# Two transformer blocks on one core: the order of the high and the low product in odd PSUM banks

## The chip, the cores and the metric

The kernel runs on one core of a Trainium2 chip. The metric is the device time of one execution in microseconds; the time before is the median of 3 runs, 2604.29 us (2602.85 to 2604.52).

## The reference

The input is one sequence of 256 tokens with 2048 features (fp32), and a context of 256 tokens. Two blocks are applied in turn, and everything is computed in fp32:

```python
def reference(...):
    x = first_block(x, c, ctx, c_ctx, w_mod, ...)     # modulated norm, MLA + neighbourhood attention + Fourier mixing,
    return second_block(x, norm_mix_g_2, w_in_2, ...) # then a conv FFN; sliding-window + stick-breaking attention, SwiGLU FFN

def conv_ffn(h, w_up, conv_w, conv_b, w_down):
    u = h @ w_up                                       # 2048 -> 2 x 5632
    ...
    return (jax.nn.silu(gate) * val) @ w_down          # 5632 -> 2048

def swiglu(h, w_in, w_down):
    gate, up = jnp.split(h @ w_in, 2, axis=-1)
    return (jax.nn.silu(gate) * up) @ w_down
```

Most of the arithmetic is weight matrices times 256 tokens: the projections into the attention branches and out of them, and the two feed-forward networks.

## The kernel before

All weights come in one stream of chunks of 128 x 1024 fp32 (512 KB), loaded by SyncE into a ring. TensorE multiplies in fp32r, which keeps fewer bits than fp32, so each operand is split in two: ScalarE copies a chunk to its high part (`split_hi`, L424), VectorE subtracts that from the chunk for the low part (`split_lo`, L437). Activations are kept as high and low parts too, side by side: `pair[:, kt, 0]` is the high part of k-tile kt (128 features x 256 tokens), `pair[:, kt, 1]` the low part, `hid` and `oq` likewise. A product then is high x high + high x low + low x high. There are three forms of it:

- `features` (L477): the weights are the stationary operand, the output has features as its partitions and fills one PSUM bank of 512 columns. High weights are multiplied with both parts of the activation in one matmul of 512 columns (columns 0 to 255 get high x high, 256 to 511 high x low), and low weights with the high part in one of 256 columns, added to columns 256 to 511. VectorE later adds the two halves of the bank.
- `three` (L487) and `tokens` (L493): three matmuls of equal size each.

`features` is what the change touches. In a tile's first k-tile (`first`) the matmul of 512 columns comes first, since it clears the bank, at L482, and then the one of 256 at L483. In all later ones the matmul of 256 columns comes first (L484), then that of 512 (L485).

`group` (L462) runs over a number of chunks. For every chunk it waits until the low part is there, for every k-tile in it calls `jobs`, and lets the last matmul of the chunk free the chunk's buffer (`weights_used`), for which ScalarE waits before it splits the chunk four places on. `wide` (L2107) is the usual `jobs`: for one k-tile it goes over four output tiles m = 0 to 3, each with its own 128 columns of weights and its own bank, the banks being 0 to 3 or 4 to 7, in the "out" projection also 3 to 6 or 7, 0, 1, 2. So the bank changes with every pair of matmuls, and its parity alternates. The groups of k-tiles are: "up" and "up2" 22 groups of 16 k-tiles each, "down" 4 of 44, "out" 3 of 16, "out2" 4 of 16, "qa" 2, "qkb" 4 of 16, "bra" 4 of 8. "kva" has two banks in this form and two in the `tokens` form with 256 columns, and the gates take two banks a k-tile over four k-tiles a chunk, with attention work in between. Three ends run column by column instead: in the last four k-tiles of "out" (L2136 on), of "down" and of "out2" (`by_column`, L503) all four k-tiles of one bank follow each other, then the next bank. The final "down2" uses the `tokens` form.

TensorE's order is written out by hand, in the order of the calls. There is no planner.

Of the kernel before, what the change touches and what calls it, by code (L numbers as in the profile page):

```python
# [208 lines left out]
def two_blocks(nc, stream, cvec_d, c_bc_d, vecs_d, xc_d, x_d, rpb, w_fnet, base_tab, rope_tab, dft_tab, na_mask,  # L209
               stick_tab, dist_tab, g_bc_d, out_d):  # L210
    ctx = ExitStack()
    with ctx:
# [264 lines left out]
        def features(e, bank, whi, wlo, act, first, last):  # L477

            out = ps[:, bank, :]
            both_ = act.rearrange("p s t -> p (s t)")  # L480
            if first:
                e.matmul(out, whi, both_, start=True, stop=False)  # L482
                return e.matmul(out[:, T:2 * T], wlo, act[:, 0, :], start=False, stop=False)  # L483
            e.matmul(out[:, T:2 * T], wlo, act[:, 0, :], start=False, stop=False)  # L484
            return e.matmul(out, whi, both_, start=False, stop=last)  # L485
# [17 lines left out]
        def by_column(e, c, banks, act, kt0):  # L503

            e.wait_ge(lo_ready, c + 2)
            for m in range(4):
                for k in range(4):
                    ch = c + k // 2
                    r = features(e, banks[m], split_view(hi, ch, 2, GW)[:, k % 2, tok(m)],
                                 split_view(lo, ch, 2, GW)[:, k % 2, tok(m)], act(kt0 + k), False, k == 3)  # L510
                    if m == 3 and k == 1:
                        r.then_inc(weights_used, 1)
                r.then_inc(column_done if m < 3 else weights_used, 1)
# [1253 lines left out]
        def _(e):  # L1767
# [339 lines left out]
            def wide(banks, act, n=4):  # L2107

                def jobs(kt, whi, wlo, first_, last):
                    for m in range(n):  # L2110
                        r = features(e, banks[m], whi[:, m * P:(m + 1) * P], wlo[:, m * P:(m + 1) * P], act(kt), first_, last)
                    return r
                return jobs
# [23 lines left out]
            for m in range(4):  # L2137
                for k in range(4):
                    r = features(e, 3 + m, split_view(hi, c + k // 2, 2, GW)[:, k % 2, tok(m)],
                                 split_view(lo, c + k // 2, 2, GW)[:, k % 2, tok(m)], po(KT - 4 + k), False, k == 3)  # L2140
                    if m == 3 and k == 1:
                        r.then_inc(weights_used, 1)
                r.then_inc(column_done if m < 3 else weights_used, 1)
# [420 lines left out]
```

## Time and profile before

| what | value |
|---|---|
| median of 3 runs | 2604.29 us |
| profiled execution, its own time | 2603.8 us |
| its span, first to last instruction | 2602.0 us |
| matmuls, weight loads | 14852 each |
| PE busy | 2577.6 us, 99% |
| VectorE busy | 1763.6 us, 68% |
| ScalarE busy | 1217.2 us, 47% |
| `features` stretch, first to last start | 444.2 to 2350.3 us |

The page gives busy time by engine, the span in 40 slices, the chain of work that ended last, and the costliest groups of instructions. PE is TensorE's matmuls, PEld its weight loads, which overlap them. The duration recorded for a matmul runs from its start until its end, and the next one starts before that end, so the distance between two starts has to be taken from the timeline. In a view of stretches, the number in brackets counts all matmuls under way in the stretch, those that had started shortly before it too.

### The profile page before, as it was taken

What the parts mean: (1) busy time and instruction counts of PE and PEld (TensorE: products, weight loads), DVE (VectorE), ACT (ScalarE), POOL (GpSimd) and SP (SyncE); (2) the same over time, 40 slices, a digit from 0 to 9 for tenths busy, and PEclk for the clock granted to TensorE, in tenths of its full rate; (3) what the DMA queues carried; (4) which work ended last, traced back from release to release, by engine and by line L of the source; (5) the groups of instructions that cost most, each with busy time, mean ns of one, the idle gap of its engine ahead of it and who ended that gap; (6) DMA issues with size and microseconds to landing.
All of it is one profiled execution on the core that took longest, in us unless ns stands there. A gap on an engine that the chain in (4) does not pass through costs nothing.

```text
span 2602.0 us, 36329 instructions
## 1 busy us (share of the span) xinstructions
PE 2577.6 (99%) x14852; PEld 2213.3 (85%) x14852; DVE 1763.6 (68%) x2432; ACT 1217.2 (47%) x1602; POOL 33.3 (1%) x30
## 2 busy tenths in 40 slices
PE   8999999999999999999999999999999999999998
PEld 5788778888888888888888888899888888888887
DVE  3377977888888877555656677676766666665444
ACT  4442444455555555444433555545544444444443
POOL 2100000000000000000000000000000000000000
PEclk9999999999999999999999999999999999999999
DMA  9887975677777655555555544465555555555554
GB/s 392 352 311 267 335 245 177 215 250 233 240 235 240 206 192 184 195 187 193 183 190 188 170 138 138 154 194 189 189 189 190 190 189 192 187 188 199 194 192 139
DMA packets 151414, 548.72 MB, mean 211 GB/s; under 512 B 16976, under 2 KB 18896, under 8 KB 150352
## 3 DMA queue, kind: packets, MB, share of 16 engines
q1 hardware_dynamic: 148464, 540.34, 61.8%
q10 hardware_dynamic: 2784, 6.06, 0.8%
q8 instruction: 117, 1.92, 0.3%
q14 instruction: 49, 0.40, 0.0%
HBM read 543.72 MB, written 2.10 MB: 210 GB/s over the span
## 4 chain that ended last, share of the span: by engine, by line
PE 95%; DVE 3%; DMA 1%; ACT 1%; issue 0%; ACTq 0%; SPq 0%; DVEq 0%
PE ps L485 42%; PE ps L484 21%; PE ps L497 5%; PE ps L496 5%; PE ps L495 5%; PE ps L489 3%; PE ps L490 3%; PE ps L491 3%; PE ps L482 3%; PE ps L483 1%; PE ps L1783 1%; DVE raw L448 1%; PE ps L2005 1%; DVE lo L437 1%; PE ps L1974 1%; DMA xc<-in_xc 0%
## 5 line engine op out<-in xcount | busy, mean ns | idle before, releaser
L437 DVE TENSOR_TENSOR lo<-raw,hi 128x1024 fp32r<-128x1024 f32 x815 | 993.6, 1224 | 713.4 <-ACT hi L424 711.4
L485 PE MATMUL ps<-pair,hi 128*128 128x512 f32 x3994 | 1390.8, 392 | 0.0
L424 ACT ACTIVATE hi<-raw 128x1024 fp32r<-128x1024 f32 x815 | 860.5, 1059 | 1055.2 <-PE ps L485 763.9
L484 PE MATMUL ps<-pair,lo 128*128 128x256 f32 x3994 | 1120.3, 280 | 0.1
L485 PEld LDWEIGHTS ps<-pair,hi 128*128 128x128 f32 x3994 | 750.4, 188 | 161.0
L484 PEld LDWEIGHTS ps<-pair,lo 128*128 128x128 f32 x3994 | 750.1, 188 | 6.3 <-issue 2.7
L485 PE MATMUL ps<-hid,hi 128*128 128x512 f32 x688 | 238.7, 392 | 0.0
L484 PE MATMUL ps<-hid,lo 128*128 128x256 f32 x688 | 192.4, 280 | 0.0
L1332 DVE TENSOR_REDUCE tmp<-ps 128x256 f32<-128x512 f32 x244 | 165.8, 684 | 0.4
L448 DVE CUSTOM_DVE_ANT_0 raw<-raw,c_bc 128x1024 f32<-128x1024 f32 x128 | 153.1, 1220 | 0.4 <-DMA raw<-in_stream 0.4
L485 PEld LDWEIGHTS ps<-hid,hi 128*128 128x128 f32 x688 | 129.2, 188 | 28.3
L495 PE MATMUL ps<-hi,hid 128*128 128x512 f32 x352 | 137.3, 390 | 0.0
L496 PE MATMUL ps<-lo,hid 128*128 128x512 f32 x352 | 137.1, 389 | 0.0
L497 PE MATMUL ps<-hi,hid 128*128 128x512 f32 x352 | 137.1, 389 | 0.0
L484 PEld LDWEIGHTS ps<-hid,lo 128*128 128x128 f32 x688 | 129.2, 188 | 0.2
L482 PE MATMUL ps<-pair,hi 128*128 128x512 f32 x262 | 95.8, 398 | 1.4 <-DVE pair L648 1.4
L489 PE MATMUL ps<-both,hi 128*128 128x512 f32 (+1 forms) x272 | 96.0, 353 | 0.6 <-DVE both L1178 0.4
L491 PE MATMUL ps<-both,lo 128*128 128x512 f32 (+1 forms) x272 | 93.2, 343 | 0.0
L490 PE MATMUL ps<-both,hi 128*128 128x512 f32 (+1 forms) x272 | 93.1, 342 | 0.0
L495 PEld LDWEIGHTS ps<-hi,hid 128*128 128x128 f32 x352 | 66.1, 188 | 13.8 <-DVE lo L437 0.2
L497 PEld LDWEIGHTS ps<-hi,hid 128*128 128x128 f32 x352 | 66.1, 188 | 13.7
L496 PEld LDWEIGHTS ps<-lo,hid 128*128 128x128 f32 x352 | 66.1, 188 | 13.5
(360 smaller groups left out, 2577.0 us busy)
## 6 DMA issues: line engine op xcount, KB each, us to landing
raw<-in_stream SPq DMA_DIRECT2D x983, 512.0 KB, 4.2
raw_deep<-in_stream SPq DMA_DIRECT2D x31, 512.0 KB, 9.3
xc<-in_xc SPq DMA_DIRECT2D x4, 1024.0 KB, 8.2
x<-in_x ACTq DMA_DIRECT2D x1, 2048.0 KB, 8.9
c_bc<-in_c_bc SPq DMA_DIRECT2D x1, 1024.0 KB, 6.2
bias<-in_rpb ACTq DMA_DIRECT2D x4, 256.0 KB, 4.6
g_bc<-in_g_bc ACTq DMA_DIRECT2D x1, 1024.0 KB, 4.8
out<-out_sb SPq DMA_DIRECT2D x4, 256.0 KB, 2.7
```

The source lines that it names most:

```text
L424: e.activation(hi[:, c % R, :], raw_of(p), ACT.Copy).then_inc(hi_ready, 1)
L437: e.tensor_tensor(lo[:, c % R, :], raw_of(p), hi[:, c % R, :].bitcast(F32), ALU.subtract)\
L448: e.tensor_tensor_reduce(out=raw_of(p), in0=raw_of(p), in1=c_bc[:, (i % 2) * CH:(i % 2 + 1) * CH], scale=1.0, scalar=0.0, op0=ALU.mult, op ...
L482: e.matmul(out, whi, both_, start=True, stop=False)
L484: e.matmul(out[:, T:2 * T], wlo, act[:, 0, :], start=False, stop=False)
L485: return e.matmul(out, whi, both_, start=False, stop=last)
L489: e.matmul(out, whi, ahi, start=first, stop=False, skip_group_check=True)
L490: e.matmul(out, whi, alo, start=False, stop=False, skip_group_check=True)
L491: return e.matmul(out, wlo, ahi, start=False, stop=last, skip_group_check=True)
L495: e.matmul(out, alo, whi, start=first, stop=False)
L496: e.matmul(out, ahi, wlo, start=False, stop=False)
L497: return e.matmul(out, ahi, whi, start=False, stop=last)
```

## The change

In an odd bank a pair that is neither the tile's first nor its last now runs the matmul of 512 columns first and the one of 256 second, as the first pair of a tile always did. Even banks, the first pair and the last pair are as before. The operands, the sums and all semaphores stay.

```diff
             out = ps[:, bank, :]
             both_ = act.rearrange("p s t -> p (s t)")
-            if first:
-                e.matmul(out, whi, both_, start=True, stop=False)
+            if first or (bank % 2 and not last):
+                e.matmul(out, whi, both_, start=first, stop=False)
                 return e.matmul(out[:, T:2 * T], wlo, act[:, 0, :], start=False, stop=False)
             e.matmul(out[:, T:2 * T], wlo, act[:, 0, :], start=False, stop=False)
             return e.matmul(out, whi, both_, start=False, stop=last)
```

## Rows read from the trace of the kernel before

**Rows 1.** The page: busy times, slices of the clock, the chain, the groups.
```profile
PE 2577.6 (99%) x14852; PEld 2213.3 (85%) x14852; DVE 1763.6 (68%) x2432; ACT 1217.2 (47%) x1602; POOL 33.3 (1%) x30
...
PEclk9999999999999999999999999999999999999999
...
PE ps L485 42%; PE ps L484 21%; PE ps L497 5%; PE ps L496 5%; PE ps L495 5%; PE ps L489 3%; PE ps L490 3%; PE ps L491 3%; PE ps L482 3%; PE ps L483 1%; PE ps L1783 1%; DVE raw L448 1%; PE ps L2005 1%; DVE lo L437 1%; PE ps L1974 1%; DMA xc<-in_xc 0%
...
L485 PE MATMUL ps<-pair,hi 128*128 128x512 f32 x3994 | 1390.8, 392 | 0.0
...
L484 PE MATMUL ps<-pair,lo 128*128 128x256 f32 x3994 | 1120.3, 280 | 0.1
L485 PEld LDWEIGHTS ps<-pair,hi 128*128 128x128 f32 x3994 | 750.4, 188 | 161.0
```

**Rows 2.** Waits of PE, longest in total first: us, times, longest.
```profile
PE ps L1829 <- ACT sqx_home L736: 8.0, 2, 7.6
PE ps L482 <- DVE pair L648: 1.4, 1, 1.4
PE ps L1829 <- ACT sq_acc L736: 1.4, 1, 1.4
```

**Rows 3.** Timeline of PE over the start of an "up" group: start, duration, instruction.
```profile
672.93 0.28 PE L484 MATMUL ps<-pair,lo 128*128 128x256 f32 x1
673.04 0.39 PE L485 MATMUL ps<-pair,hi 128*128 128x512 f32 x1
673.27 0.39 PE L482 MATMUL ps<-pair,hi 128*128 128x512 f32 x1
673.50 0.28 PE L483 MATMUL ps<-pair,lo 128*128 128x256 f32 x1
...
674.54 0.28 PE L483 MATMUL ps<-pair,lo 128*128 128x256 f32 x1
674.66 0.28 PE L484 MATMUL ps<-pair,lo 128*128 128x256 f32 x1
674.78 0.39 PE L485 MATMUL ps<-pair,hi 128*128 128x512 f32 x1
```

**Rows 4.** Timeline, first matmul of the third up group, the first and the fourth down group.
```profile
562.30 0.39 PE L482 MATMUL ps<-pair,hi 128*128 128x512 f32 x1
...
1006.17 0.39 PE L482 MATMUL ps<-hid,hi 128*128 128x512 f32 x1
...
1189.23 0.39 PE L482 MATMUL ps<-hid,hi 128*128 128x512 f32 x1
```

**Rows 5.** Stretches: three of 512 columns, of 256, last stage (512 columns).
```profile
135.00:187.00 52.00, 52.00 (x224) 1.00 0.80 309
...
1728.00:1772.00 44.00, 44.00 (x377) 1.00 0.56 179
2400.00:2590.00 190.00, 190.00 (x840) 1.00 0.53 177
```

**Rows 6.** Timeline of PE in "kva": one period of ten, and the next one's start.
```profile
1298.26 0.28 PE L484 MATMUL ps<-pair,lo 128*128 128x256 f32 x1
...
1299.68 0.28 PE L484 MATMUL ps<-pair,lo 128*128 128x256 f32 x1
...
1301.10 0.28 PE L484 MATMUL ps<-pair,lo 128*128 128x256 f32 x1
```

**Rows 7.** Waits of ScalarE: us, times, longest.
```profile
ACT hi L424 <- PE ps L485: 763.9, 504, 3.4
```

## The prediction

> **What bounds the kernel.** I began with the page: busy shares, the slices, the chain and the groups. TensorE is busy for 2577.6 of 2602.0 us, its granted clock is full (2.4 GHz) in all 40 slices, and of the chain that ended last 95% is PE, 63% of it on the two lines that the change permutes, L485 and L484 [rows 1]. Next the waits of PE: the longest is 8.0 us at the start, and none is on L484 or L485 [rows 2]. So what sets the time between 444 and 2350 us, where the feature-form products run, is how far apart TensorE starts its matmuls, and nothing else. The busy durations do not tell that: 392 ns for a product with 512 columns and 280 ns for one with 256 [rows 1] add up to 672 ns, while the timeline shows the starts of a pair (low product, then high product) about 347 ns apart; the records overlap. So all that follows uses starts, not durations.
>
> **What the change does to the stream.** The same instructions are issued, with the same operands. In an odd bank the product with 512 columns (call it H, the high part against both halves of the activation) comes ahead of the one with 256 columns (L). Exempt are a tile's first product, which has H first in every bank already, and its last, which keeps L first. Counted from the code: the feature form is called 5024 times, half of them on odd banks; of these 2512, the 14 of 16 (42 of 44 in "down", 6 of 8 in "bra") that are neither first nor last give 84 + 616 + 336 + 56 + 14 + 112 + 224 + 48 + 112 + 616 = 2218 flipped calls (out, up, down, qa, kva, qkb, gates, bra, out2, up2). Where banks follow each other with alternating parity, two banks were L H L H and become L H H L. Each flip therefore takes out one step H to L and one step L to H, and puts in one step H to H and one step L to L. The three column-by-column ends (out, down, out2) have six odd tiles with three flipped calls in a row, which make one such exchange in place of three: 2218 - 12 = 2206 exchanges. The sum is 2206 times the price of one exchange (HH + LL against HL + LH).
>
> **What one exchange costs.** The trace of before holds both steps, once each per group of tiles: at a group's start the last H of the old group is followed by the first H of the new one, and after the first k-tile (H L H L H L H L) comes L H, so an L follows an L [rows 3]. The two steps themselves look harmless: H to H 0.23 us, as H to L, and L to L 0.12 us, as L to H (0.11 to 0.12). But rows to 0.01 us can't tell 2 ns, and a delay may show a few starts later. So I take whole groups. An "up" group is 64 pairs with one exchange in it, a "down" group 176 pairs with one. Twenty up groups take 1006.17 - 562.30 = 443.87 us, 22.1935 each; three down groups take 1189.23 - 1006.17 = 183.06, 61.020 each [rows 4]. With p for an alternating pair and x for an exchange: 64p + x = 22.1935 and 176p + x = 61.020, so p = 38.8265/112 = 346.67 ns and x = 22.1935 - 64 x 0.34667 = 0.0068 us. So x = 7 ns, give or take 2 for the rounding of the rows. 2206 x 7 ns = 15.4 us.
>
> A second estimate, from streams of one size. The three products of 512 columns each in 135:187 give (224 counted, of which about two had started before) 52/222 = 234 ns from start to start, those of 256 columns in 1728:1772 give 44/374 = 117.6 ns [rows 5]. A pair made of these would take 352 ns, 5 ns more than an alternating pair's 346.7. After the change half of the steps are between like sizes, so a unit of two pairs would take half of 2 x 5 more: 5 ns an exchange, 11 us. Alternation seems to be the cheap order in this layout of the operands.
>
> Bounds. Below: the last stage's stream of 512 columns, with other operands, goes at 190/838 = 226.7 ns [rows 5]. If H to H cost that and L to L the 117.6, a like-sized pair would be 344.3, 2.4 ns under the alternating one, and an exchange -2.4 ns: -5.3 us. Above: the "kva" group repeats L H L H and six more L in 1.42 us (1298.26, 1299.68, 1301.10) [rows 6]. By alternating pairs and 117.6 ns for the six it would be 2 x 346.7 + 6 x 117.6 = 1399 ns; it is 21 more over ten steps, 2.1 a step. At that price the four steps of a unit lose 8.4 ns: +18.5 us. Between -5.3 and +18.5 I take 6.4 ns, close to the group boundaries, because these are the very steps, with the very operands, that the change multiplies; the streams pull it down a little. 2206 x 6.4 = 14.1 us.
>
> [...]
>
> **What else moves.** The semaphore that frees a chunk's weights rides on its last product. With banks 0 to 3 or 4 to 7 that is now L instead of H: it starts 230 ns after its H rather than 117 ns after its L, and ends 0.28 us after its start rather than 0.39, so it comes within some 2 ns of where it came. ScalarE, which waits 763.9 us in total for L485 [rows 7], is idle long before; the first product of a chunk waits for the low weights already, so the high ones need no new wait; no queue, DMA or evacuation is reordered. If that cover were gone, the PE waits would show lines that [rows 2] has not. A tile's last product is as before, so the sums are ready at the same point. Cost: nothing.
>
> **Rivals.**
> *Slower, a second weight load uncovered.* A load is recorded at 188 ns [rows 1], an L start lasts only 117. If two L in a row left the second load bare, each exchange would cost 188 - 117 = 71 ns: 2206 x 71 = +157 us. Against: in 1728:1772 each product of 256 columns has its own load and they run at 117.6 ns for 44 us [rows 5].
> *No change.* The distance belongs to the matmul, not to its neighbour; the order is free, x is 0 and the 7 ns at the group boundaries come from something else there (the extra waits at a group's start). For: HH and LL rows look as HL and LH [rows 3]. Against: the L to L step has no added wait near it, and the streams say 5 ns with no boundary in them. 2603.8 + 0 to 5 us.
> *Faster.* The step from a long product to a short one carries a bubble that a second long one does not meet; TensorE runs like-sized neighbours as in the last stage, -2.4 ns an exchange, 2206 x -2.4 = -5.3 us: about 2599. It decides if the mean of H to H plus L to L in the new stream falls under 346.7. For: 226.7 ns in [rows 5]. Against: the other stream of 512 columns, at 234.
> *Slower by twice.* The stream does not settle and every exchange pays as the steps of "kva" do and more, 8.4 to 14 ns: +18.5 to +31 us.
>
> **How the numbers follow.** Forecast (5 to 8.4 ns an exchange): 0.64. Twice: 0.09. Uncovered load: 0.02. No change: 0.17. Faster: 0.08. The sum stands on the profiled execution, 2603.8 us (2602.0 span and 1.8 around it), 0.5 under the median of the runs, 2604.3: 2603.8 + 14.1 = 2617.9, and from the median 2618.4. I say 2618. The forecast's own range is 2614 to 2623. To hold 8 in 10 it reaches down into "no change", to 2603.5, and up a little into "twice", to 2625; outside are most of the faster case, the rest of "twice" and the uncovered load. A measurement of this kernel can tell 0.2%, 5.2 us. Slower by more than that: 0.64 + 0.09 + 0.02 = 0.75; within it: 0.17 and a part of the faster case that ends below 0.2%, 0.19; faster: 0.06.
>
> **What would show it.** Right: granted clock at full, the same counts, still no PE wait on the feature lines; the up groups 28 exchanges x 6.4 ns longer, 22.19 to about 22.37 us, the down groups 84 x 6.4 ns, 61.02 to 61.56; the last stage (2350 us on) unchanged in length. Wrong: up groups at 22.19 (no change) or under it (faster), at 24.2 (71 ns an exchange); or the added time in waits of PE on ScalarE's or VectorE's parts, which would put the cause with the semaphores. Most doubtful is that a price seen at isolated steps holds when they come every two pairs.

## The result and the profile after

The changed kernel takes 2625.20 us (median of 5 runs, 2625.04 to 2626.66) against 2604.29 us: 0.83% slower, ratio 1.0083 with a 95% interval of 1.0072 to 1.0093, so 20.9 us more. The profiled execution takes 2625.04 us with a span of 2623.2 us, 21.2 us over the span before.

The page of the changed kernel answers to [rows 1]. L482 and L483 are now the pairs with the high part first (the tiles' first ones and the flipped ones), L484 and L485 those with the low part first.

```profile
PE 2599.5 (99%) x14852; PEld 2216.5 (84%) x14852; DVE 1763.4 (67%) x2432; ACT 1216.5 (46%) x1602; POOL 33.3 (1%) x30
PEclk9999999999999999999999999999999999999999
...
L482 PE MATMUL ps<-pair,hi 128*128 128x512 f32 x2120 | 831.9, 397 | 1.4 <-DVE pair L648 1.4
L485 PE MATMUL ps<-pair,hi 128*128 128x512 f32 x2136 | 831.8, 394 | 0.0
L484 PE MATMUL ps<-pair,lo 128*128 128x256 f32 x2136 | 602.4, 282 | 0.0
L483 PE MATMUL ps<-pair,lo 128*128 128x256 f32 x2120 | 595.4, 281 | 0.0
```

The same 14852 matmuls, the clock granted in full in every slice, VectorE and ScalarE as busy as before. The clock and extra work are out. The counts also tell that the change did what it says: 2120 pairs on `pair` begin with H (L482), where 262 did.

The timeline of PE in the middle of an up group of the changed kernel (start, duration, instruction), in the place of the alternation that [rows 3] begin with:

```profile
700.05 0.28 PE L483 MATMUL ps<-pair,lo 128*128 128x256 f32 x1
700.17 0.28 PE L484 MATMUL ps<-pair,lo 128*128 128x256 f32 x1
700.29 0.39 PE L485 MATMUL ps<-pair,hi 128*128 128x512 f32 x1
700.52 0.40 PE L482 MATMUL ps<-pair,hi 128*128 128x512 f32 x1
700.75 0.28 PE L483 MATMUL ps<-pair,lo 128*128 128x256 f32 x1
```

L L H H, as planned, one unit of two pairs in 0.70 us, with no hole. Single rows again look as before; the loss is a few ns a step, and means over many starts of the timeline place it. Taken over k-tiles 3 to 14 of each of the last twenty up groups (960 pairs), the kernel before has 229.2 ns from H to L and 117.5 from L to H. The changed kernel has 232.9 from H to H, 118.3 from L to L, 117.5 from L to H, and 234.6 from H to L. So of the 10.0 ns that a unit of two pairs loses, 4.6 lie in the two steps that the change puts in, and 5.4 in its step from H to L, which was there before and had cost 229.2.

Group starts show the same loss, as in [rows 4]: the third up group, the first and the fourth down group of the changed kernel.

```profile
563.24 0.39 PE L482 MATMUL ps<-pair,hi 128*128 128x512 f32 x1
...
1012.70 0.39 PE L482 MATMUL ps<-hid,hi 128*128 128x512 f32 x1
...
1198.28 0.39 PE L482 MATMUL ps<-hid,hi 128*128 128x512 f32 x1
```

An up group takes (1012.70 - 563.24)/20 = 22.473 us instead of 22.1935, a down group (1198.28 - 1012.70)/3 = 61.860 instead of 61.020. There are 28 exchanges in the one and 84 in the other: 0.2795/28 = 10.0 ns and 0.840/84 = 10.0 ns. Two groups of such different length agree on the price.

The last stage lies outside the change. Its rows (count, min/median/max ns, first and last start), of the kernel before:

```profile
L495 PE MATMUL ps<-hi,hid x352: 388/389/477, 2350.5 to 2593.8; 128*128 128x512 f32 x176
```

and of the changed kernel:

```profile
L495 PE MATMUL ps<-hi,hid x352: 387/389/477, 2371.7 to 2615.0; 128*128 128x512 f32 x176
```

It starts 21.2 us later and is as long, 243.3 us. The first feature product starts at 443.8 us instead of 444.2, so the whole loss, 21.6 us, lies in the feature stretch. 2206 exchanges x 10.0 ns would be 22.1; the half microsecond between was not traced further (the gates' pairs are cut up by attention work, where an exchange can be missing).

Waits of PE in the changed kernel, beside [rows 2] (us, times, longest), and below them those of ScalarE, beside [rows 7]:

```profile
PE ps L1829 <- ACT sqx_home L736: 8.2, 2, 7.8
PE ps L482 <- DVE pair L648: 1.4, 1, 1.4
PE ps L1829 <- ACT sq_acc L736: 1.4, 1, 1.4
```

```profile
ACT hi L424 <- PE ps L483: 637.4, 412, 3.5
...
ACT hi L424 <- PE ps L485: 148.6, 92, 2.2
```

PE has no new wait. ScalarE's wait for the feature lines is 786 us in place of 763.9, now split over L483 and L485 by which product ends a chunk: it waits 22 us more because TensorE takes 21 more.

### The profile page after: what moved, and what is told of

The parts are those of the page before. It is cut to its first block, busy times and chain, and to the rows that moved or that the text cites. A ratio compares the mean times of both kernels' runs of the same rounds, so it can differ in the third digit from the quotient of the medians.

```text
span 2623.2 us, 36329 instructions
## 1 busy us (share of the span) xinstructions
PE 2599.5 (99%) x14852; PEld 2216.5 (84%) x14852; DVE 1763.4 (67%) x2432; ACT 1216.5 (46%) x1602; POOL 33.3 (1%) x30
## 4 chain that ended last, share of the span: by engine, by line
PE 94%; DVE 3%; DMA 1%; ACT 1%; issue 0%; ACTq 0%; SPq 0%; DVEq 0%
PE ps L482 22%; PE ps L485 22%; PE ps L484 11%; PE ps L483 11%; PE ps L497 4%; PE ps L496 4%; PE ps L495 4%; PE ps L489 3%; PE ps L491 3%; PE ps L490 3%; DVE raw L448 1%; PE ps L1783 1%; DVE lo L437 1%; PE ps L2005 1%; DMA raw<-in_stream 0%; DMA xc<-in_xc 0%
## 5 line engine op out<-in xcount | busy, mean ns | idle before, releaser
L482 PE MATMUL ps<-pair,hi 128*128 128x512 f32 x2120 | 831.9, 397 | 1.4 <-DVE pair L648 1.4
L485 PE MATMUL ps<-pair,hi 128*128 128x512 f32 x2136 | 831.8, 394 | 0.0
L484 PE MATMUL ps<-pair,lo 128*128 128x256 f32 x2136 | 602.4, 282 | 0.0
L483 PE MATMUL ps<-pair,lo 128*128 128x256 f32 x2120 | 595.4, 281 | 0.0
L484 PEld LDWEIGHTS ps<-pair,lo 128*128 128x128 f32 x2136 | 400.8, 188 | 91.5 <-issue 2.6
L483 PEld LDWEIGHTS ps<-pair,lo 128*128 128x128 f32 x2120 | 397.7, 188 | 83.7
L485 PEld LDWEIGHTS ps<-pair,hi 128*128 128x128 f32 x2136 | 404.8, 190 | 9.1
L482 PEld LDWEIGHTS ps<-pair,hi 128*128 128x128 f32 x2120 | 398.6, 188 | 12.2 <-issue 3.5
L482 PE MATMUL ps<-hid,hi 128*128 128x512 f32 x352 | 138.8, 396 | 0.0
L485 PE MATMUL ps<-hid,hi 128*128 128x512 f32 x352 | 137.9, 394 | 0.0
L483 PE MATMUL ps<-hid,lo 128*128 128x256 f32 x352 | 98.9, 281 | 0.0
L484 PE MATMUL ps<-hid,lo 128*128 128x256 f32 x352 | 98.8, 281 | 0.0
```

Of the source, the lines that this page charges most:

```text
L482: e.matmul(out, whi, both_, start=first, stop=False)
```

## The experiments

One view serves for all kernels below: the stretch from 1900 to 2300 us, within up2 (stretch, length, PE busy with the number of matmuls, granted clock, DMA share, GB/s). Less the two under way at its start, 800 us divided by the number of matmuls is the time of a pair. The kernel before:

```profile
1900.00:2300.00 400.00, 400.00 (x2309) 1.00 0.58 190
```

and the changed kernel:

```profile
1900.00:2300.00 400.00, 400.00 (x2280) 1.00 0.56 187
```

800/2307 = 346.8 ns and 800/2278 = 351.2 ns a pair, so 8.8 ns a unit of two pairs by an average that has the unflipped first and last k-tiles in it.

**All banks high first.** Is it the neighbours, or is it that an L adds to columns that the H just before it has written, in its own bank?

```diff
-            if first:
-                e.matmul(out, whi, both_, start=True, stop=False)
+            if first or not last:
+                e.matmul(out, whi, both_, start=first, stop=False)
```

> Every pair but a tile's last runs H (512 columns) first and L (256) second, in all banks. H and L still alternate strictly; what every pair now has is an L that adds to the columns that the H just before it has written, in the same bank, as the flipped pairs of the change have. Theory 1 (like-sized neighbours are what costs): alternation is kept, so up groups stay at 22.19 to 22.21 us and the time within 5 us of the kernel before. Rival (H then L in the same bank costs, 9 ns a flipped pair by the changed kernel): twice as many flipped pairs as the change, some 4430, so twice its loss, +40 us; up groups at about 22.7.

```profile
1900.00:2300.00 400.00, 400.00 (x2309) 1.00 0.55 190
```

2604.51 us against 2604.47 for the kernel before, run beside it (ratio 1.0000, 0.9990 to 1.0009), and 2309 matmuls in the stretch as in the kernel before. Twice as many pairs are turned as in the change and nothing is lost. The rival of the same bank is out.

**Two low, two high.** The order of sizes of the change, without an H followed by the L of its own bank (k-tiles other than a tile's first, in `wide`):

```diff
+                    for m in range(0, n, 2):
+                        for i in (m, m + 1):
+                            e.matmul(half(banks[i], 1), wlo[:, tok(i)], act(kt)[:, 0, :], start=False, stop=False)
+                        for i in (m, m + 1):
+                            r = e.matmul(ps[:, banks[i], :], whi[:, tok(i)], ..., start=False, stop=last)
```

> In the groups of four banks each pair of banks m, m+1 runs L(m) L(m+1) H(m) H(m+1), in place of L H L H. The order of sizes is that of the change (one LL and one HH step per two pairs, about 2090 exchanges), but no H is followed by an L of its own bank. Theory 1 (like-sized neighbours): the full loss, 2090 x 9.5 ns = +20 us, up groups near 22.47 us as in the changed kernel. Rival (same bank, H then L): no loss, within 5 us of before, up groups at 22.19.

```profile
1900.00:2300.00 400.00, 400.00 (x2279) 1.00 0.55 188
```

2624.50 us, ratio 1.0078 (1.0063 to 1.0093): +20.0 us. With 2086 HH steps more than before (counted in its trace) that is 9.6 ns an exchange. So it is the order of sizes alone, whichever bank each goes to.

**Turned every two pairs, every eight pairs.** What does an exchange cost where it is rarer?

```diff
+        calls = [0]
...
+            calls[0] += 1
-            if first:
-                e.matmul(out, whi, both_, start=True, stop=False)
+            if first or (calls[0] // 2 % 2 and not last):      # // 8 in the other
+                e.matmul(out, whi, both_, start=first, stop=False)
```

> The order is turned every two pairs rather than every pair (two pairs L H, two pairs H L, and so on, counted over all calls): one exchange per four pairs, about 1110, half of those of the change. Theory 1 with a price of its own for every exchange: 7 ns where they stand alone up to 9.5 where they are dense, so +8 to +11 us. Theory 1 in the form that only a strict alternation is fast and each break spoils the pairs around it: between +11 and +20. Rival (same bank, H then L): half of the pairs are flipped as in the change, so the same +20 us.

```profile
1900.00:2300.00 400.00, 400.00 (x2299) 1.00 0.55 189
```

> The order is turned every eight pairs: one exchange per 16 pairs, about 280. Half of the pairs are flipped, as in the change. Theory 1: 280 x 7 to 9.5 ns = +2 to +3 us, the same within the measurement. Rival (same bank, H then L): +20 us.

```profile
1900.00:2300.00 400.00, 400.00 (x2306) 1.00 0.55 190
```

Every two pairs: 2611.41 us, ratio 1.0028 (1.0017 to 1.0039), +6.9 us, and 1112 HH steps more: 6.2 ns each (4 to 9). Every eight: 2607.36 us, ratio 1.0010 (1.0001 to 1.0019), +2.9 us for 317 steps: 9 ns, but anything from 1 to 16 by the interval, so its time only excludes the 20 us of the rival. The +6.9 us of the first is a little under the +8 that the cheapest form of theory 1 had. The group starts, taken as in [rows 4], say more. From the third up group to the fourth down group the kernel before takes 1189.23 - 562.30 = 626.93 us. Turned every two pairs it is 1192.20 - 562.41 = 629.79, 2.86 more for 406 more HH steps, 7.0 ns each. Turned every eight it is 1193.51 - 565.68 = 627.83, 0.90 more for 113, 8.0 ns each. So an exchange costs 7 to 8 ns both where there is one in 16 pairs and where there is one in four, about what the group boundaries gave. Only with one in every two pairs does it reach 10.

**The place of the operands.** The prediction had found two speeds for products of 512 columns, 234 and 227 ns, in stages whose operands lie at different places in SBUF. So the activations were moved: pair, both, hid and all behind them. A weight slice of a product is 128 fp32, 512 bytes, in a partition. Counted in those, high and low weights lie at 0 and the activations at 416; call the difference the distance. Two places were tried first, with both orders:

```diff
-        top[0] += (32 - top[0]) % 128
+        top[0] += (0 - top[0]) % 128        # 64 in the other two; distances 0 and 448
...
-        hid2, _ = place("hid2", [P, FT, 2, T], F32R, reg + 96)
+        hid2, _ = place("hid2", [P, FT, 2, T], F32R, reg + 128)        # reg + 64 in the other two
```

> The kernel before, with the activations (pair, both, hid and all behind them) placed at a multiple of 128 bytes in a partition, where the weights' high and low parts lie already; they were 32 bytes past one. hid2 of the last stage stays at a multiple of 128. Theory (a): where both operands lie at a multiple of 128 bytes, as in the last stage alone (226.7 ns a start of 512 columns, against 234 elsewhere), the long products go at 227 in any company; the alternating pair falls from 346.7 to about 344, the time by up to 12 us, to some 2592, and the other stages with 512 columns gain 3% too. Theory (b), place has no part in it: 2604. Rival (c): the alternating pair is fast at 32 alone and goes at 351 here, +20 us.

```profile
135.00:180.00 45.00, 45.00 (x201) 1.00 0.77 300
1900.00:2300.00 400.00, 400.00 (x2269) 1.00 0.55 186
```

> The changed kernel with the same placement at a multiple of 128 bytes. Theory (a): the price of like-sized neighbours belongs to the placement 32 bytes off and is gone here: within 5 us of the kernel before with this placement, so some 2592. Theory (b), the price belongs to the sizes alone: 21 us above the kernel before with this placement, as at 32 bytes.

```profile
1900.00:2300.00 400.00, 400.00 (x2296) 1.00 0.56 188
```

> The kernel before with the activations 64 bytes past a multiple of 128 (hid2 again at a multiple). If the place matters only in steps of 64 bytes, this runs as at 0; if every place off the 128 grid acts alike, as at 32, 2604.

```profile
1900.00:2300.00 400.00, 400.00 (x2267) 1.00 0.56 187
```

> The changed kernel with the activations 64 bytes past a multiple of 128. Like-sized neighbours cost here what they cost at 32 (+21 us over its partner at 64) or nothing, by the same two theories; the partner at 64 and the pair at 0 tell which.

```profile
1900.00:2300.00 400.00, 400.00 (x2304) 1.00 0.57 189
```

The kernel before itself, run beside each set of kernels from here on, took 2603.9 us. With the activations moved, the order before takes 2631.57 us at 0 (ratio 1.0107, 1.0092 to 1.0122) and 2632.03 at 448 (1.0109, 1.0094 to 1.0124); the changed order 2615.74 (1.0045, 1.0028 to 1.0062) and 2603.72 (0.9999, 0.9990 to 1.0008). The sign turns: the same edit that costs 21 us at 416 gains 16 at distance 0 and 28 at 448. For the order before, rival (c) came near at 0 (it had +20 us and a pair at 351 ns), and 448 ran as 0 did, as the expectation's first case had it. That the changed order would gain was in no theory. Of (a), one half holds: at distance 0 the products of 512 columns in company of their like go at 45/199 = 226 ns, where they took 234 [rows 5]. But the alternating pair does not follow, it rises to 800/2267 = 352.9 ns.

At 448 the same means as above, over k-tiles 3 to 14 of twenty up groups, are 235.0 ns from H to L and 118.3 from L to H in the order before. In the changed order they are 225.8 from H to H, 118.3 from L to L, 113.3 from L to H and 235.8 from H to L. Here, after a long product, another long one starts 10 ns sooner than a short one does; at 416 the difference was under 2.

The two kernels at 0 hold a mistake: there hid2, of the last stage, went to distance 128 rather than 0. The last stage of the first:

```profile
L495 PE MATMUL ps<-hi,hid x352: 390/393/479, 2372.3 to 2621.4; 128*128 128x512 f32 x176
```

249.1 us in place of 243.3: 5.8 us of the loss at 0 are not the features'.

**Both moved, and 480.** Does the distance decide, or the place of the activations by itself?

```diff
+        top[0] += 96
         hi, _ = place("hi", [P, R, CH], F32R)
...
-        top[0] += (32 - top[0]) % 128
+        top[0] += (0 - top[0]) % 512        # 480, without the first line and with hid2 at reg + 32, in the other two
```

> Weights and activations of the kernel before both move by the same 96 bytes: the high and low weight parts (and hid2) to 96 past a multiple of 512 bytes, pair, both and hid from 416 past one to a multiple. (Counted in 512 bytes, one weight slice, the places so far were 0 for the weights and 416, 448 and 0 for the activations; the run called at 64 is that at 448, and the ones called at 0 also moved hid2 to 128.) Theory (d), the distance between the two places decides: as the kernel before, 2604 us, pairs at 346.7 ns. Rival (e), the place of the activations decides by itself: as at 0, 2632 us less the 6 that the moved hid2 cost there, so 2626.

```profile
1900.00:2300.00 400.00, 400.00 (x2309) 1.00 0.58 190
```

> The changed kernel with the same move. Theory (d): as the changed kernel, 2625 us, 21 above its partner. Rival (e): as at 0, 2616 less 6 for hid2, so 2610, below its partner.

```profile
1900.00:2300.00 400.00, 400.00 (x2280) 1.00 0.58 188
```

2603.74 us (1.0000, 0.9990 to 1.0009) and 2625.20 (1.0082, 1.0067 to 1.0097): the kernel before and the changed one to the count of the stretch, though the activations lie where at distance 0 they gave 2632 and 2616. Rival (e) is out. It is the distance.

The distance to what? The weights' parts are also written, by ScalarE and VectorE, while TensorE reads, and neither theory speaks of that. The two traces tell: in k-tiles 3 to 14 of the twenty up groups every unit of two pairs takes 692 to 694 ns in the kernel before and 705 to 707 at 448, whether ScalarE, VectorE or both are at work beside it. So it is not those writes; the loss is there in every unit.

> The kernel before with the activations 480 past a multiple of 512, between 448 and 0, at both of which this order took 2632; hid2 stays at 0. If the loss goes smoothly with the distance: about 2630. If 416 is one of several fast places for the alternating order: near 2604.

```profile
1900.00:2300.00 400.00, 400.00 (x2268) 1.00 0.58 187
```

> The changed kernel at 480, between 448 (2604) and 0 (2616): about 2610 if it goes smoothly, in any case below its partner, if the sign of the change turns between 416 and 448 for good.

```profile
1900.00:2300.00 400.00, 400.00 (x2280) 1.00 0.57 188
```

2634.06 (1.0113, 1.0096 to 1.0130) and 2626.02 us (1.0084, 1.0069 to 1.0099). The alternating order is near the 2630 of a smooth run; the changed one is below its partner, as expected, but 16 us slower than a smooth run between its neighbours would be.

**Below 416.** Here the weights' parts move down past two small tensors to 128, and the activations to the place that gives 384, 352 or 288; hid2 at distance 0.

```diff
-        first_mod, _ = place("first_mod", [P, KT, 4])
-        first_gain, _ = place("first_gain", [P, KT, 2])
         hi, _ = place("hi", [P, R, CH], F32R)
         lo, _ = place("lo", [P, R, CH], F32R)
+        first_mod, _ = place("first_mod", [P, KT, 4])
+        first_gain, _ = place("first_gain", [P, KT, 2])
...
-        top[0] += (32 - top[0]) % 128
+        top[0] += (0 - top[0]) % 512        # 384; 480 for 352, 416 for 288
...
```

> The kernel before with the weights' parts at 128 past a multiple of 512 bytes and the activations at 0, so a distance of 384 in place of 416; hid2 at distance 0 as before. If the alternating order is fast on the whole lower side of 448: about 2604. If 416 is a single good place: 2632, as at 448, 480 and 0.

```profile
1900.00:2300.00 400.00, 400.00 (x2282) 1.00 0.56 187
```

> The changed kernel at a distance of 384. If the two orders trade places by the distance as between 416 and 448: below its partner when the partner is slow, 21 us above when the partner is at 2604.

```profile
1900.00:2300.00 400.00, 400.00 (x2297) 1.00 0.56 189
```

> The kernel before at a distance of 352. As for 384: 2604 if there is a fast side, 2632 if 416 stands alone.

```profile
1900.00:2300.00 400.00, 400.00 (x2287) 1.00 0.56 188
```

> The kernel before at a distance of 288 bytes, 128 under 416. If the pattern repeats every 128 bytes: 2604. If it repeats only every 512: unknown, between 2592 (the long products at 227 ns as at distance 0) and 2634, the slowest so far.

```profile
1900.00:2300.00 400.00, 400.00 (x2307) 1.00 0.56 190
```

All together, time in us and ns a pair from 1900 to 2300 us; at 0 the time has the 5.8 us of the last stage in it:

| distance, bytes | low first everywhere | the changed order | difference |
|---|---|---|---|
| 288 | 2603.74, 347.1 | not run | |
| 352 | 2622.19, 350.1 | not run | |
| 384 | 2622.92, 350.9 | 2613.41, 348.6 | -9.5 us |
| 416 | 2604, 346.8 | 2625, 351.2 | +21 us |
| 448 | 2632.03, 353.2 | 2603.72, 347.5 | -28.3 us |
| 480 | 2634.06, 353.0 | 2626.02, 351.2 | -8.0 us |
| 0 | 2631.57, 352.9 | 2615.74, 348.7 | -15.8 us |

The fast places for the alternating order are 416 and, 128 bytes below it, 288 (ratio 1.0001, 0.9991 to 1.0010), with slow ones between (384: 1.0073, 1.0058 to 1.0088; 352: 1.0070, 1.0055 to 1.0085). So neither case of the expectation for 384 came: it is neither on a fast side nor at 2632. A strict period of 128 bytes is ruled out, since 352 and 480 differ by 12 us, though 288 and 416 agree. The changed order at 384 (1.0038, 1.0024 to 1.0052) is below its partner, as expected. Of five distances with both orders the change loses at one alone, the one at which the kernel stood. No kernel here beats the kernel before; the changed order at 448 and the old one at 288 equal it.

## Why the prediction was right and wrong

*What bounds the kernel* was right: TensorE's starts alone, no wait, the clock in full.

*The count of exchanges* was right: 2206 from the code; the trace has 2268 HH steps (an H followed by an H) where there were 65, so 2203 more.

*The direction and the cause* were right: H L H L was the cheap order in this layout, and breaking it costs. All banks high first (0.0 us) and two low, two high (+20.0 us) show that it is the order of sizes.

*The price of an exchange* is the step that failed. The sum was "2206 times the price of one exchange (HH + LL against HL + LH)", and the 6.4 ns in it were taken "close to the group boundaries, because these are the very steps" that the change multiplies. Measured are 10.0 ns in whole up and down groups (9.5 by the time: 20.9 us/2206). That took the time to 2625.20, just past the range's upper end of 2625. The prediction took a step's price to belong to the step, whatever stands around it. The two new steps together do cost only 4.6 ns more than the two that they replace; the other 5.4 ns are in the step from H to L that stayed in each unit, which went from 229.2 to 234.6 ns and which the sum had left at its old price. The second estimate makes the same assumption in "half of the steps are between like sizes, so a unit of two pairs would take half of 2 x 5 more", and drew the price down further. The 7 ns of a lone exchange were measured rightly, and every two pairs gave about the same (7.0 ns by the group starts); they were a bad guide to one in every two pairs. Even they were not in the exchanged steps: in the same twenty up groups of the kernel before, H to H (228.4 ns) and L to L (118.4) together take what H to L and L to H take, 347 ns, while the first k-tile is 5.0 ns longer than four alternating pairs and the second 1.6. The prediction had allowed that a delay may show a few starts later, but did not ask what such delays do when the next exchange comes before they are over. The last line of the prediction named this doubt, but the chances gave it only 0.09.

The changed order's 351.2 ns a pair is what like-sized streams add up to, 234 + 117.6 = 352, so that the whole of 2 x 5 ns would have been the right price. That is luck of this distance. At 448 the same two stages run at 233.3 and 117.8 ns a start, 351.1 together, and the changed order at 347.5; at 0 at 226.7 and 120.0, 346.6 together, and the changed order at 348.7. (The 117.6 itself takes three products off the count and not the two of the sum beside it; the starts of that stage are 117.3 apart. It changes nothing in the price.)

*The upper bound* from kva, 8.4 ns an exchange, was no bound: its stream has six L in a row, a different pattern, and the measured price lies above.

*The cover* was right: no new wait, the release of the chunks as before, the last stage unchanged in length.

*The rivals.* The uncovered load (+157 us) did not come: units of 0.70 us. "No change" is refuted by the interval. "Slower by twice", 8.4 to 14 ns and +18.5 to +31 us, is where the result fell, near its lower edge; its words "the stream does not settle" fit a loss that is in every unit. "Faster" did not happen here, but at four other distances the changed order was indeed the faster one, and at 448 with the pattern that this rival named: after a long product a second long one starts in 225.8 ns, a short one in 235.8. The argument against it, "the other stream of 512 columns, at 234", held for 416; at 0 that stream too ran at 226 ns.

What stays open is why. That the distance between the weight slice and the moving operand decides suggests that the weight load and the stream of the matmul beside it meet somewhere on their way out of SBUF. That is not shown: no run here looked inside it, and none moved the high and the low part apart. Nor was the distance held and both moved at any other place than 416.

## What to carry to other kernels

When TensorE has no waits left, the order of long and short matmuls and the place of their operands in SBUF are one setting with two knobs: an order tuned at one place says nothing about another, so try both together. Take the price from groups long enough to show single ns, and do not scale the price of a lone irregularity to a dense one: it slows the steps around it, and dense ones do so more. Streams of one size are no safe guide either (351.1 ns a pair at 448, where the mixed order took 347.5); where the new pattern stands nowhere in the trace, widen the range upwards. If a kernel has an unexplained alignment of some odd 32 bytes, suspect that it was found by trial, and measure it again after any reordering.

## What the runs showed of the hardware

Weights' slices and moving activations that lie 416 bytes apart (modulo 512) take 346.8 ns for a pair of 256 and 512 columns, those 448 apart 353.2, with the low product first, at the same clock, sizes and counts; moving both by 96 bytes changes nothing. The Trainium skill, TensorE: Matmul & The Clock Gate, section "Step-by-step: what each phase is for", says that loading the next tile's weights takes no SBUF read bandwidth from the running matmul, having a port of its own. No run here tells ports apart. But 32 bytes more between these two operands cost the order before 28 us (2604 and 2632), the same for every unit whatever the other engines do, while moving both operands together cost nothing; so the weight load and the running matmul do not look independent here. That they meet in a port is not shown.

That the sign of a reorder turns with 32 bytes (+21 us at 416, -28 us at 448) I had not expected at all; nor that a stage outside the change, the last one, takes 249.1 us instead of 243.3 when its stationary operand, here the activation, moves by 128 bytes.
